# Gate and up products of x times the norm's weight, scaled by the row factor as they leave PSUM, in a two-layer decode step on one Trainium2 core

**Trace summary.** The page is one execution under the profiler, slowest core; times in us unless marked ns, Lnnn a source line. Parts: engine busy times, 40 slices in busy tenths (PEclk is TensorE's granted clock), DMA queues, the critical chain, the costliest instruction groups (busy, mean ns, idle before and its releaser), DMA issues.

```text
span 1695.5 us, 34617 instructions
## 1 busy us (share of the span) xinstructions
PE 1611.2 (95%) x10896; PEld 1537.7 (91%) x10896; DVE 1029.3 (61%) x1557; ACT 941.8 (56%) x1654; POOL 458.9 (27%) x519
## 2 busy tenths in 40 slices
PE   6988999999999989999989889999999999899999
PEld 6876999999999989999978669999999999899999
DVE  5567777778544655554375667777785536555533
ACT  5685777777634444443356957776775343444432
POOL 1123356766620000000012223667666100000000
PEclk9999999999999999999999999999999999999999
DMA  6321365544444434444443123545445444344443
GB/s 225 119 74 50 113 187 151 151 147 141 146 144 136 160 105 149 148 149 156 140 149 120 53 68 117 187 144 156 145 128 173 133 137 150 112 148 148 149 149 118
DMA packets 114227, 232.02 MB, mean 137 GB/s; under 512 B 12849, under 2 KB 78450, under 8 KB 113970
## 3 DMA queue, kind: packets, MB, share of 16 engines
q1 hardware_dynamic: 111890, 222.94, 42.3%
q0 software_dynamic: 2208, 7.51, 1.3%
HBM read 227.93 MB, written 2.46 MB: 136 GB/s over the span
## 4 chain that ended last, share of the span: by engine, by line
PE 74%; ACT 9%; DVE 5%; issue 5%; DVEq 3%; ACTq 3%; POOLq 1%; DMA 0%; POOL 0%
PE PS L712 47%; PE PS L956 18%; ACT L1193 2%; PE PS L989 1%; PE PS L990 1%; PE PS L737 1%; PE PS L951 1%; ACTq L1197 1%; ACT lt_hi L1193 1%; ACT ksqp L1193 1%; DVEq L1720 1%; ACT r_hi L1193 1%; DVE xc L1722 1%; POOLq L653 1%; DVEq L1922 1%
## 5 line engine op out<-in xcount | busy, mean ns | idle before, releaser
L1634 DVE TENSOR_TENSOR w_lo<-raw,w_hi 128x1024 fp32r<-128x1024 f32 x258 | 317.0, 1229 | 287.6 <-ACT w_hi L1193 274.8
L712 PE MATMUL PS<-h_hi,w_hi 128*128 128x320 f32 x1360 | 430.0, 316 | 30.9 <-DVE h_lo L1637 20.8
L712 PE MATMUL PS<-h_lo,w_hi 128*128 128x320 f32 x1360 | 425.0, 312 | 0.0
L712 PE MATMUL PS<-h_hi,w_lo 128*128 128x320 f32 x1360 | 424.8, 312 | 0.0
L1193 ACT ACTIVATE w_hi<-raw 128x1024 fp32r<-128x1024 f32 x258 | 272.1, 1056 | 160.4 <-PE PS L712 134.8
L712 PEld LDWEIGHTS PS<-h_hi,w_hi 128*128 128x128 f32 x1360 | 259.4, 191 | 39.1 <-issue 16.6
L712 PEld LDWEIGHTS PS<-h_lo,w_hi 128*128 128x128 f32 x1360 | 259.8, 191 | 0.5
L712 PEld LDWEIGHTS PS<-h_hi,w_lo 128*128 128x128 f32 x1360 | 259.6, 191 | 0.0
L956 PE MATMUL PS<-comb_hi,lt_hi 128*128 128x288 f32 x1024 | 239.8, 315 | 0.0
L1193 ACT ACTIVATE ksqp<-PS 128x512 f32<-128x512 f32 x256 | 152.7, 596 | 144.8 <-PE PS L956 142.6
L1980 DVE TENSOR_REDUCE kss<-ksqp 128x8 f32<-128x512 f32 x256 | 172.8, 680 | 95.6 <-ACT ksqp L1193 95.2
(11 more groups left out here) (293 smaller groups left out, 2647.7 us busy)
## 6 DMA issues: line engine op xcount, KB each, us to landing
raw<-in_stream SPq DMA_DIRECT2D x258, 512.0 KB, 3.5
tpage<-in_tcache SPq DMA_DIRECT2D x256, 192.0 KB, 2.4
rrow<-in_rcache SPq DMA_DIRECT2D x256, 128.0 KB, 2.6
x<-in_xT SPq DMA_DIRECT2D x2, 640.0 KB, 5.4
sbias<-in_sbias POOLq DMA_DIRECT2D x2, 640.0 KB, 5.6
out_yT<-x SPq DMA_DIRECT2D x4, 320.0 KB, 2.2
const<-in_consts SPq DMA_DIRECT2D x1, 1088.0 KB
wgate<-in_wgate POOLq DMA_DIRECT2D x2, 512.0 KB, 3.8
```

The costliest lines, as they stand in the source:

```text
L712: done = mm(out, w[:, slot, c], a, start=first and n == 0 and m == 0, stop=last and n == len(pairs) - 1 and m == 2)
L1634: V.tensor_tensor(w_lo[:, s, :], raw[:, s, :], f(w_hi[:, s, :]), ALU.subtract).then_inc(lo_done.sem, 1)
```

**Starting point.**

- time, median of 3 runs: 1698.06 us (1695.97 to 1698.8)
- profiled execution: time, span: 1697.11 us, 1695.5 us
- busy share of TensorE, VectorE, ScalarE, GpSimd: 95%, 61%, 56%, 27%
- TensorE's share of the chain that ended last: 74%
- TensorE's wait for h_lo ahead of the gate and up units, first and second layer: 5.2 us, 5.2 us
- TensorE's waits for mg_lo, whole run: 3.1 us in 2

**Computes.**

```python
x = x + jnp.sum(gates * proj, axis=2) @ lp['w_out']
hf = rms_norm(x, lp['ffn_norm'])      # x * rsqrt(mean(x*x) + EPS) * g
x = x + (jax.nn.silu(hf @ lp['w_gate']) * (hf @ lp['w_up'])) @ lp['w_down']
```

**Patch.** TensorE now multiplies the gate and up weights with x times the gain only. `ffn` on ScalarE and VectorE splits each tile of that (h_hi, h_lo) right after the tile's update, and the factor rb is multiplied in as each gate and up result is read from PSUM (fgs, fus). The first gate unit is issued ahead of the sum of squares. GpSimd adds the squares of tiles 0 to 6, so the sum takes two matmuls instead of eight. The first two output units are taken in two halves each. Each weight split is placed behind the unit that frees its slot, and the banks of the loop and of the first down unit are in another order. `norm` loses its parameters and serves only the start of a layer.

```diff
+    fgs, fus = sb("fgs", [128, 2, T], on=st5), sb("fus", [128, 2, T], on=st5)
...
+    ht_ready = Signal("h_scaled", 4)
+    hh_ready = Signal("h_hi_ready", 4 + KT)
+    h_ready = Signal("h_ready", 4 + KT, credit=1)
+    sq_added = Signal("squares_added", 1)
...
+    ff_p = Signal("ffn_gate_scaled_and_product", 2 * NF)
...
+            pool.wait_ge(sq_ready.sem, sq_ready.at(l, KT + 1))
+            pool.sem_inc(waits_passed, 1)
+            for m in range(1, KT - 1):
+                pool.wait_ge(sq_ready.sem, sq_ready.at(l, KT + m + 1))
+                pool.sem_inc(waits_passed, 1)
+                nc.gpsimd.tensor_tensor(tmpf[:, 0, :], tmpf[:, 0, :], tmpf[:, m, :], ALU.add)
+                last = pool.drain()
+            last.then_inc(sq_added.sem, 1)
...
         def ffn(l):
-            for m in range(KT):
-                pe.wait_ge(lo_done.sem, lo_done.at(l, U_E + m + 1))
-                pe.wait_ge(bank_free[m % 4].sem, banks.take(l, m % 4))
-                for k in range(KT):
+            def merged_product(m, ks):
+                for k in ks:
                     if m == 0:
                         pe.wait_ge(mg.sem, mg.at(l, k + 1))
                     done = tiles(PS[:, m % 4, 0:T], (U_E + m) % SLOTS, [(k, mg_hi[:, k, :], mg_lo[:, k, :])],
                                  first=k == 0, last=k == KT - 1)
-                done.then_inc(unit_done.sem, 1)
-            norm(l, 1, tmpf)
+                return done
+
+            def output_unit_ready(m):
+                pe.wait_ge(lo_done.sem, lo_done.at(l, U_E + m + 1))
+                pe.wait_ge(bank_free[m % 4].sem, banks.take(l, m % 4))
+
+            for m in (0, 1):
+                output_unit_ready(m)
+                merged_product(m, range(0, 4))
+            for m in (0, 1):
+                merged_product(m, range(4, KT)).then_inc(unit_done.sem, 1)
+            for m in range(2, KT):
+                output_unit_ready(m)
+                merged_product(m, range(KT)).then_inc(unit_done.sem, 1)
+            pe.wait_ge(lo_done.sem, lo_done.at(l, U_F + 1))
+            pe.wait_ge(bank_free[0].sem, banks.take(l, 0))
+            for k in range(KT):
+                pe.wait_ge(h_ready.sem, h_ready.at(l, 4 + k + 1))
+                done = tiles(PS[:, 0, 0:T], U_F % SLOTS, [(k, h_hi[:, k, :], h_lo[:, k, :])], first=k == 0, last=k == KT - 1)
+            done.then_inc(unit_done.sem, 1)
+            pe.wait_ge(bank_free[4].sem, banks.take(l, 4))
+            pe.wait_ge(sq_added.sem, sq_added.at(l, 1))
+            mm(PS[:, 4, 0:T], ones[:], tmpf[:, 0, :], start=True, stop=False)
+            pe.wait_ge(sq_ready.sem, sq_ready.at(l, 2 * KT))
+            mm(PS[:, 4, 0:T], ones[:], tmpf[:, KT - 1, :], start=False, stop=True).then_inc(norm_sum.sem, 1)
+            full_unit(l, U_F + 1, (U_F + 1) % SLOTS, 1)
             with pe.Fori(0, 7) as i:
-                banks.enter(i, [0, 1, 2, 3, 5, 6])
-                first_unit(l, i * 6 + U_F, U_F % SLOTS, 0, 1)
-                for j, b in ((1, 1), (2, 2), (3, 3), (4, 5), (5, 6)):
-                    full_unit(l, i * 6 + (U_F + j), (U_F + j) % SLOTS, b)
+                banks.enter(i, [2, 3, 5, 6, 0, 1])
+                for j, b in enumerate((2, 3, 5, 6, 0, 1)):
+                    full_unit(l, i * 6 + (U_F + 2 + j), (U_F + 2 + j) % SLOTS, b)
                 banks.leave(7)
-            for j in (42, 43):
-                full_unit(l, U_F + j, (U_F + j) % SLOTS, j - 42)
-
-            def down(u, k, slot, first=False, last=False):
+
+            def down(u, k, slot, first=False):
 
                 pe.wait_ge(lo_done.sem, lo_done.at(l, u + 1))
                 pe.wait_ge(hid.sem, hid.at(l, k + 1))
-                for m in range(KT):
+                for m in (4, 7, 2, 3, 5, 6, 0, 1) if first else range(KT):
                     if first:
                         pe.wait_ge(bank_free[m].sem, banks.take(l, m))
-                    ins_ = tiles(PS[:, m, 0:T], slot, [(m, hid_of(hid_hi, k), hid_of(hid_lo, k))], first=first, last=last)
-                    if m == KT - 1:
-                        ins_.then_inc(unit_done.sem, 1)
-                    elif last:
-                        ins_.then_inc(down_mm.sem, 1)
+                    ins_ = tiles(PS[:, m, 0:T], slot, [(m, hid_of(hid_hi, k), hid_of(hid_lo, k))], first=first, last=False)
+                ins_.then_inc(unit_done.sem, 1)
...
         def ffn(l):
+            split(l, U_E + 2)
             for m in range(KT):
-                split(l, U_E + m + 2)
+                if m < KT - 1:
+                    split(l, U_E + m + 3)
                 act.wait_ge(x_ready.sem, x_ready.at(l, KT + m + 1))
                 if m == 0:
                     act.wait_ge(mgh.sem, mgh.at(l, 8))
+                A(h_hi[:, m, :], x[:, m, :], ACT.Copy, scale=v("ffn_g", m)).then_inc(hh_ready.sem, 1)
                 A(tmpf[:, m, :], x[:, m, :], ACT.Square).then_inc(sq_ready.sem, 1)
+            split(l, U_F + 2)
             act.wait_ge(norm_sum.sem, norm_sum.at(l, 2))
             rs(rb[:], PS[:, 4, 0:T], D).then_inc(rb_ready.sem, 1)
             release(4)
-            for j in range(4):
-                act.wait_ge(ht_ready.sem, ht_ready.at(l, 4 + j + 1))
-                A(h_hi[:, 2 * j:2 * j + 2, :], tmpf[:, 2 * j:2 * j + 2, :], ACT.Copy).then_inc(hh_ready.sem, 1)
-
...
-
-                u = i * step + c
-                split(l, c + 2, i, step)
-                act.wait_ge(unit_done.sem, unit_done.at(l, u + 1))
-                A(fth[:, s, :], PS[:, bank, 0:T], ACT.Tanh, scale=0.5).then_inc(ff_t.sem, 1)
+
+            def hidden(fi, c, i, step, s):
+
                 split(l, c + 3, i, step)
-                act.wait_ge(ff_p.sem, ff_p.at(l, fi + 1))
+                act.wait_ge(ff_p.sem, ff_p.at(l, fi * 2 + 1))
+                A(fth[:, s, :], fgs[:, s, :], ACT.Tanh, scale=0.5).then_inc(ff_t.sem, 1)
+                split(l, c + 4, i, step)
+                act.wait_ge(ff_p.sem, ff_p.at(l, fi * 2 + 2))
                 dst = hid_hi[:, fi, :] if isinstance(fi, int) else hid_hi[:, bass.ds(fi, 1), :].rearrange("p o t -> p (o t)")
                 A(dst, fhd[:, s, :], ACT.Copy).then_inc(ff_h.sem, 1)
 
 
+            hidden(0, U_F, 0, 0, 0)
             with act.Fori(0, 7) as i:
                 for j in range(3):
-                    hidden(i * 3 + j, U_F + 2 * j, i, 6, (0, 2, 5)[j], j % 2)
-            hidden(21, U_F + 42, 0, 0, 0, 0)
+                    hidden(i * 3 + (1 + j), U_F + 2 + 2 * j, i, 6, (1 + j) % 2)
             with act.Fori(0, 6) as i:
                 for j in range(3):
-                    split(l, U_G + 2 + j, i, 3)
-            split(l, U_G + 20)
+                    split(l, U_G + 3 + j, i, 3)
             split(l, U_G + 21)
...
         def ffn(l):
+            split(l, U_E + 2)
             for m in range(KT):
-                split(l, U_E + m + 2)
                 dve.wait_ge(unit_done.sem, unit_done.at(l, U_E + m + 1))
                 V.scalar_tensor_tensor(x[:, m, :], PS[:, m % 4, 0:T], 0.5, x[:, m, :], ALU.mult, ALU.add).then_inc(x_ready.sem, 1)
                 release(m % 4)
-            norm(l, 1, tmpf, "ffn_g")
+                if m < KT - 1:
+                    split(l, U_E + m + 3)
+                dve.wait_ge(hh_ready.sem, hh_ready.at(l, 4 + m + 1))
+                V.scalar_tensor_tensor(h_lo[:, m, :], x[:, m, :], v("ffn_g", m), f(h_hi[:, m, :]),
+                                       ALU.mult, ALU.subtract).then_inc(h_ready.sem, 1)
+            split(l, U_F + 2)
 
             def hidden(fi, c, i, step, gb, ub, s):
-                split(l, c + 2, i, step)
                 u = i * step + c
-                dve.wait_ge(ff_t.sem, ff_t.at(l, fi + 1))
-                V.scalar_tensor_tensor(fth[:, s, :], fth[:, s, :], 1.0, PS[:, gb, 0:T], ALU.add, ALU.mult)
+                dve.wait_ge(unit_done.sem, unit_done.at(l, u + 1))
+                if isinstance(fi, int):
+                    dve.wait_ge(rb_ready.sem, rb_ready.at(l, 2))
+                V.tensor_tensor(fgs[:, s, :], PS[:, gb, 0:T], rb[:], ALU.mult).then_inc(ff_p.sem, 1)
                 release(gb)
                 split(l, c + 3, i, step)
+                dve.wait_ge(ff_t.sem, ff_t.at(l, fi + 1))
+                V.scalar_tensor_tensor(fth[:, s, :], fth[:, s, :], 1.0, fgs[:, s, :], ALU.add, ALU.mult)
                 dve.wait_ge(unit_done.sem, unit_done.at(l, u + 2))
-
-                V.tensor_tensor(fhd[:, s, :], fth[:, s, :], PS[:, ub, 0:T], ALU.mult).then_inc(ff_p.sem, 1)
+                V.tensor_tensor(fus[:, s, :], PS[:, ub, 0:T], rb[:], ALU.mult)
                 release(ub)
+                V.tensor_tensor(fhd[:, s, :], fth[:, s, :], fus[:, s, :], ALU.mult).then_inc(ff_p.sem, 1)
+                split(l, c + 4, i, step)
                 dve.wait_ge(ff_h.sem, ff_h.at(l, fi + 1))
                 if isinstance(fi, int):
                     lo(hid_lo[:, fi, :], fhd[:, s, :], hid_hi[:, fi, :]).then_inc(hid.sem, 1)
@@ -2109,14 +2137,13 @@
```

(86 more changed lines are left out.)

**Outcome.** The edit saved 1.6% of the run time.

The kernel takes 1671.15 us (median of 4 runs, 1670.23 to 1672.2), beside 1697.01 us for the kernel before on the same chip: 25.9 us less, ratio 0.9842, 95% interval 0.9826 to 0.9857.

A forecast was written before the change was run, and what follows sets the result against it. TensorE alone was taken to set the time at the turn. The turn's 8.6 us, the clock's 2.3, the hidden 1.57 us wait and 0.2 for banks made 12.6 us a layer, 25 for two: 1,673 us, between 1,668 and 1,681.

The forecast's parts named there:

- The 9.71 us between the output product and the gate product: Turn from output to gate product: four of sixteen passes remain, 1.1 us, so the turn loses about 8.6 us a layer.
- The first gate unit: Directly behind the output product: seven earlier tiles give TensorE 3.1 us of matmuls while the last tile is prepared, no wait.
- the subtraction for h_lo: Last tile before the first gate unit: update, copy and subtraction were put at about half a microsecond each.
- a wait of 1.57 us for the low parts of the last operand tiles: First two output units: four tiles of the second unit, 1.76 us, fill the 1.57 us wait for mg_lo.
- The end of a wait for a bank at the start of the down product: The ends of the bank waits were to give 0.2 us a layer.
- The longer chain in the loop: Gate and up loop: VectorE about 70% busy, not 56%; slower only if the chain outgrew a pair's 7.04 us.
- The factor: Row factor of the norm: to come at about 612 us, when TensorE works on the second unit.
- The weight split that waits behind the factor: Third weight split, behind the factor: to end near 614.5 us, before the 616 us at which it is wanted.
- the one on the clock: Behind the turn's pause: mean granted clock 0.95 over 45.5 us against 1.00 later; without the pause some 2.3 us return.

**Why the prediction was right, and where one step was wrong.**

The main cause: the gate and up products no longer wait for the norm. TensorE is the engine that sets the time, and before the change it stood idle (5.24 us a layer) or ran at half clock from the sum of squares until h was split. With the change kept but the sum put ahead of the first gate unit again, and that unit told to wait for the row factor, the kernel took 1685.31 us instead of 1671.15 us, 7.5 us a layer more from the first output matmul to the first down matmul. That is over half of the 13 us by which each layer became shorter.

The other two parts were shown as well. Eight matmuls of the sum of squares instead of two, without GpSimd's help, brought back 3.2 us a layer (1679.21 us). The halves of the first two output units, alone in the kernel before, took 1.7 us from the output product (30.0 to 28.3 us) and made the kernel 0.9979 of what it was (95% interval 0.9962 to 0.9996). Together 7.5 + 3.2 + 1.7 = 12.4 us a layer of the 12.7 and 13.1 us by which the change shortened that stretch in the two layers. The three were measured one at a time, two on the kernel after and one on the kernel before, so their adding up supports this account and does not prove it.

Point by point:

- Forecast was 1,673 us, 25 us less; measured was 1671.15 us, 25.9 us less. By layer, 12.6 us were forecast and 13.3 and 13.5 us measured in the trace.
- The 9.71 us between the output product and the gate product were to shrink to four passes of 1.1 us. They did: no pause is left in the trace there.
- The first gate unit was to find its h tiles ready. It did, although one operand of the reasoning was wrong: the subtraction for h_lo was put at about half a microsecond, and it took 1.17 us beside GpSimd's additions, 0.55 us without them. It runs while TensorE works through a whole output unit of 3.5 us, so nothing waited. The last tile's took 0.55 us, as no addition runs then; it ended at 604.06 us, and TensorE came to that tile at 605.27 us.
- The first two output units, each taken in two halves, were to hide a wait of 1.57 us for the low parts of the last operand tiles; the output product became 1.8 us shorter (30.0 to 28.2 us).
- The end of a wait for a bank at the start of the down product was to give 0.2 us a layer; the down product became 0.5 and 0.4 us shorter.
- The longer chain in the loop (two operations more on VectorE for each pair of units) was to fit. VectorE was busy 67% of the loop where 70% was forecast, and TensorE shows no wait in it.
- The factor was to come at about 612 us, and came at 609.34 us, as the output product began and ended earlier. The weight split that waits behind the factor, for the fourth gate and up unit, was to end before TensorE wanted it; it ended at 611.92 us, and TensorE wanted it at 613.8 us (the second unit began at about 606.8 us, and two units take 7.04 us).

The step that failed is the one on the clock. The forecast said that the pause also cost 2.3 us a layer through the lower clock behind it, and that these come back because the pause goes. They did come back, but the clock was not their cause alone. Before, the first gate unit ran at half clock, and took 5.89 us in the first layer and 6.16 us in the second instead of 3.52 us; but its tiles of h came only in pairs, some 1.7 us apart, and six matmuls at half clock take 1.6 us. The clock in the kernel before (0.50, the third number from the end), and the subtractions that finish the pairs:

```profile
614.40:618.00 3.60, 3.60 (x13) 3.48 (x14) 3.53 (x7) 1.89 (x3) 0.00 (x0) 0.50 0.00 0
```

```profile
613.40 0.82 DVE L1637 TENSOR_TENSOR h_lo<-tmpf,h_hi 128x640 fp32r<-128x640 f32 x1
615.07 0.82 DVE L1637 TENSOR_TENSOR h_lo<-tmpf,h_hi 128x640 fp32r<-128x640 f32 x1
616.73 1.72 DVE L1637 TENSOR_TENSOR h_lo<-tmpf,h_hi 128x640 fp32r<-128x640 f32 x2
```

So there were two limits, and either one alone keeps the unit above 5 us. When nine matmuls that nothing reads kept TensorE at work through the pause of the kernel before, the granted clock stayed at 1.00 and the unit still took 5.10 us: it waited 0.39 us for the first pair, and 0.46 and 0.52 us for the next two. The stretch became only 0.7 to 1.0 us shorter and the kernel not measurably faster (0.9996, 0.9979 to 1.0013). In the kernel with only the first two output units in halves, the second layer's first gate unit had only 10 matmuls at half clock, and took the same 5.10 us. So of the 2.3 us about 0.9 us were the clock's alone, and the rest was to be had only because the tiles are now split beforehand. The term was right in size and wrong in cause; that this change removes both limits at once, of which the forecast named one, was its luck. Where all tiles were ready and the pause was put back, the clock alone held the unit up: the granted clock was 0.50 over 4.1 us, with 15 matmuls 0.27 us apart instead of 0.15 us, 1.8 us, and the unit took 5.53 us.

The Trainium skill, page "TensorE: Matmul & The Clock Gate", section "What's actually happening", says that the slow clock is the default and activity lifts it. The traces agree: 0.50 over the 3.6 us right behind the pause, 1.00 when matmuls filled it.

What was not tried alone is the placing of the weight splits and the order of the banks. The trace after shows TensorE's waits for split weights as they were (9.6 us against 9.4 us) and the bank wait at the start of the down product, 0.2 us a layer, gone; that these two parts did no more is read from there and not shown by a run.

**What to carry to other kernels.**

A factor that belongs to a column of the product can be multiplied in behind the product, so the matrix engine need not wait for the norm; that is worth the whole chain from the sum to the split operand, if the engine that reads the accumulators has room. Before a slow clock is given a price, look at what the slow matmuls would have waited for at full speed: here most of the loss stayed when the clock was kept up. And helping work on another engine can slow its neighbour; it is worth having where the neighbour has slack and the helped engine has none.

**What the runs showed of the hardware.**

A VectorE operation with two inputs (x and h_hi, 320 columns, and a gain per row) took 546 ns alone and 1,166 ns when a GpSimd addition of about 1.0 us overlapped it: it started 0.18 us into the addition and ended 0.35 us after it. The Trainium skill, page "SBUF — State Buffer", section "SBUF: two separate sides", says that the two engines lock a port pair they share, that a VectorE operation with two SBUF inputs contends for it with a GpSimd operation that reads SBUF, and that the one that comes second waits for the other's whole instruction. The trace agrees that VectorE is held, but by 0.62 us, where 0.82 us of the addition were still to run; whether that is a shorter hold or the coarse timing of GpSimd's records it does not show.

How long the half clock lasts is not a fixed price. Behind the same pause of 5.24 us the first gate unit had 18 and 20 matmuls at half clock in the two layers of the kernel before, and 16 and 10 in the kernel with only the first two output units in halves.
